# Sample cross-attention stepped through the prompt out-projection, and a fourth weight slot made of f32 temporaries

## The chip, the cores and the metric

The kernel runs on one Trainium2 chip, on all 8 cores, with one launch. Each core works alone on one prompt sequence and sixteen sample sequences; there is no exchange between cores. The metric is device microseconds of the slowest core.

## What is computed

A decoder of four layers is applied to 8 prompts of 2048 tokens and to 128 samples of 8 tokens. Every layer adds three terms to x, each from an RMS-normed x:

```python
for layer in range(DEPTH):
    x = x + (rg_block if layer % 2 == 0 else gla_block)(rmsnorm(x, norm_mix_g[layer]))
    x = x + cross_attn(rmsnorm(x, norm_xa_g[layer]), mem_k[layer], mem_v[layer], xa_wq[layer], xa_wo[layer])
    hid = rmsnorm(x, norm_mlp_g[layer]) @ mlp_w1[layer]
    x = x + jnp.square(jax.nn.relu(hid)) @ mlp_w2[layer]
```

The model width is 1024 and the MLP's inner width 4096. Cross-attention has 4 heads of 256 over 256 memory tokens: softmax of q k^T / 16, times v, then the projection `xa_wo`. A prompt's memory keys and values are computed once per layer (`mem_kv`) and are outputs too. Each sample has keys and values of its own, read from the caches `cache_mem_k` and `cache_mem_v` (256 x 1024 f32 each per layer and sample). The recurrent states of the mixers are outputs as well.

## The kernel before, in words

**Tiles.** x lies transposed in SBUF for the whole run: `xT` is 8 chunks of 128 features by 2176 tokens in f32, 2048 of the prompt and 128 of the core's sixteen samples. `xnT` (normed) and `actT` (input of an out-projection) have the same shape in bf16. The token axis is cut into five tiles, t = 0 to 3 of 512 prompt tokens and t = 4 of the 128 sample tokens (`TILES`, L23). Matmuls keep a 128x128 piece of weight and stream the tokens of a tile into one of 8 PSUM banks.

**Order and waits.** The program is written as one list of operations. Each names its engine and the cells that it reads and writes ("w0" is weight slot 0, "x3_1" is chunk 3 of tile 1). `_analyze` (L61) derives the waits: an operation waits for the last writer of each cell that it reads or writes and for the readers since then of each cell that it writes. Two writers of one cell are thus in order too, also where they write different halves of it. Each engine executes its own operations in the order of the list and stops at the first that has to wait. All matmuls go through the helper `MM` (L305), transposes through `TR` (L313), activations and copies of ScalarE through `ACT` (L282), and loads through `DMA` (L318).

**Weight stream.** Everything that is loaded per layer into a slot (8 KB per partition, 1 MB) comes through the class `WS` (L353), in the order of a list written by `build_plan`. All its loads are issued on POOL's queue, which is in order, and convert f32 to bf16 on the way. There are three slots (`NSLOT`), kept in a first-in, first-out free list. `_issue` puts loads in the list while a slot is free and fewer than `ahead` = 2 entries are issued and not consumed. It runs only inside `ws.next(tag)`, before and after the entry is consumed. `ws.release` puts a slot back; the next load into it then waits for the slot's last reader.

**Cross-attention** (`xa_block`, L1106). The norm is followed by the prompt's queries, scores and values for 4 heads by 5 tiles, software-pipelined in three steps s1, s2, s3; the samples' queries go to the tile `qs`. Then come the sixteen samples. For each, `ck` and `cv` are loaded into the two halves of one slot by two DMAs that both write the slot's cell. `make_kT` (L1016) transposes the keys on TensorE (16 transposes) and copies them out on VectorE and ScalarE. `attention_sample` (L1065) makes scores, their exponent, the sum and the weighted values (the last reads `cv`'s half on TensorE), and the division on VectorE. The loop emits `ws.next` and `make_kT` of sample s, then the attention of sample s-1, and then releases the slot of s-1. After the last sample, `out_proj` (L563) loops over the two halves of `xa_wo`, four output chunks of each, and the five tiles: 8 matmuls, and an add on VectorE into `xT`.

**MLP** (`mlp_block`, L1215). The norm of all five tiles is followed by 8 groups of 512 inner features by 5 tiles. `h_phase` makes relu(x W1) squared of a unit (32 matmuls), `y_phase` multiplies by the group's rows of W2 and adds into `xT` (32 matmuls, 8 adds), one unit behind. At the first tile of a group the last unit of the group before is finished first, since its two slots are needed for the new group's weights.

**Temporaries.** `tfp` holds nine f32 tiles of 516 columns, `tbp` six bf16 tiles of 1024 columns and in cross-attention two more.

Of the kernel before, what the change touches and what calls it, by code (L numbers as in the profile page):

```python
# [48 lines left out]
class Prog:  # L49
# [11 lines left out]
    def _analyze(self):  # L61
        last_w = {}
        readers = {}
        ops = self.ops
        for op in ops:
            deps = set()
            for c in op.reads:
                w = last_w.get(c)
                if w is not None:
                    deps.add(w)  # L70
            for c in op.writes:
                w = last_w.get(c)
                if w is not None:
                    deps.add(w)
                for r in readers.get(c, ()):
                    deps.add(r)
            deps.discard(op.idx)
            for c in op.reads:
                readers.setdefault(c, []).append(op.idx)
            for c in op.writes:  # L80
                last_w[c] = op.idx
                readers[c] = []
            dl = []
            for d in deps:
                dop = ops[d]
                if (not dop.dma) and (not op.dma) and dop.eng == "pe" and op.eng == "pe":
                    continue
                dl.append(d)
            op.deps = dl
            for d in dl:  # L90
                ops[d].signal = True
# [98 lines left out]
def build_program(stage=None):  # L190
# [4 lines left out]
    def enabled(kind, l=0):  # L195
        if kind == "memkv":
            return stage >= 1
        base = 2 + 3 * l
        return stage >= base + {"mix": 0, "xa": 1, "mlp": 2}[kind]
# [43 lines left out]
    with st:  # L243
        P = Prog(nc)

        def sb(name, shape, dt):
            return st.enter_context(nc.sbuf_tensor(name, list(shape), dt))
# [2 lines left out]
        xnT = sb("xnT", [128, NCH, NT], BF16)  # L250
        actT = sb("actT", [128, NCH, NT], BF16)
        slots = FreeList([(sb("wslot%d" % i, [128, 4096], BF16), "w%d" % i) for i in range(NSLOT)], "slots")
        tfp = FreeList([(sb("tf%d" % i, [128, 516], F32), "tf%d" % i) for i in range(N_TF)], "tf")
        tbp = FreeList([(sb("tb%d" % i, [128, 1024], BF16), "tb%d" % i) for i in range(N_TB)], "tb")
        banks = FreeList([(st.enter_context(nc.psum_tensor("ps%d" % i, [128, 512], F32)), "ps%d" % i)
                          for i in range(8)], "psum")
# [84 lines left out]
        def xcell(c, t):  # L341
            return "x%d_%d" % (c, t)
# [10 lines left out]
        class WS:  # L353
# [7 lines left out]
            def _issue(self, want=None):  # L361
                while (self.issued < len(self.plan) and slots.free
                       and self.issued - self.consumed < self.ahead):
                    tag, fn = self.plan[self.issued]
                    if tag.startswith("kvp") and tag != want:
                        break
                    slot = slots.get()
                    for (o, i, rd) in fn(slot[0]):
                        if isinstance(i, float):
                            MEMSET(o, i, [slot[1]])  # L370
                        else:
                            DMA("pool", o, i, rd, [slot[1]])
                    self.loaded[self.issued] = slot
                    self.issued += 1
# [30 lines left out]
        def build_plan():  # L405
            plan = []
            for l in range(DEPTH):
# [56 lines left out]
                for s in range(NSEQ_S):  # L464
                    if enabled("xa", l):
                        plan.append(("kvs%d_%d" % (l, s), kvs(s)))
                for hf in range(2):
                    if enabled("xa", l):
                        plan.append(("wo%d_%d" % (l, hf), piece_cols(xa_wo[l], hf * 512, 512)))
                for g in range(8):  # L470
                    if not enabled("mlp", l):
                        break
# [633 lines left out]
        def xa_block(l):  # L1106
# [87 lines left out]
            ws.release(kvslot)  # L1194
            tbp.put(kT[0])
            tbp.put(kT[1])
            pend = None
            for s in range(NSEQ_S + 1):
                cur = None
                if s < NSEQ_S:  # L1200
                    kvslot = ws.next("kvs%d_%d" % (l, s))
                    cur = (s, make_kT(kvslot), kvslot)
                if pend is not None:
                    ps_, pk_, pslot_ = pend
                    attention_sample(ps_, pk_, pslot_, qs, l)
                    ws.release(pslot_)
                    tbp.put(pk_[0])
                    tbp.put(pk_[1])
                pend = cur
            tbp.put(qs)  # L1210
            for x_ in extra:
                tbp.free.remove(x_)
            out_proj(["wo%d_0" % l, "wo%d_1" % l], actT, ALLA)

        def mlp_block(l):  # L1215
            norm_to_xn(PV_MLP + l * 8)
# [40 lines left out]

            prev = None
            for (g, t) in units:
                if t == 0 and prev is not None:  # L1260
                    y_phase(*prev)
                    prev = None
                hs = h_phase(g, t)
                if prev is not None:
                    y_phase(*prev)
                prev = (g, t, hs)
            y_phase(*prev)

        for l in range(DEPTH):
            if enabled("memkv"):  # L1270
                mem_kv_layer(l)
            if enabled("mix", l):
                if l % 2 == 0:
                    rg_block(l)
                else:
                    gla_block(l)
            if enabled("xa", l):
                xa_block(l)
            if enabled("mlp", l):
                mlp_block(l)  # L1280

        for t in range(len(TILES)):
            lo, n = tcols(t)
# [122 lines left out]
```

How the kernel before makes its waits and increments, by code:

```python
        def run(eng_name, eng):  # L127
            waited = {}
            for op in per_eng[eng_name]:
                need = {}
                if op.prewait is not None:
                    s, v = op.prewait
                    need[s] = max(need.get(s, 0), v)
                for d in op.deps:
                    dop = ops[d]
                    s, v = dop.sem, dop.val
                    if need.get(s, 0) < v:
                        need[s] = v
                for s, v in need.items():
                    if waited.get(s, 0) >= v:
                        continue
                    eng.wait_ge(s, v)
                    waited[s] = v
                ins = op.fn(eng)
                if op.dma:
                    ins.then_inc(op.sem, 16)
                elif op.signal:
                    ins.then_inc(op.sem, 1)
            if eng_name == "sp":
                for s, v in all_dma:
                    if waited.get(s, 0) < v:
                        eng.wait_ge(s, v)
```

## Time and profile before

| | us |
|---|---|
| two timed runs | 6520.63 and 6888.3, median 6704.47 |
| profiled execution, device time | 6516.65 |
| its span, first to last instruction of the slowest core (core 5) | 6515.1 |
| spans of the eight cores | 6486.0 to 6515.1 |
| mean granted TensorE clock | 0.800 to 0.806 of 2.4 GHz |

| engine, core 5 | busy us | share of the span | instructions |
|---|---|---|---|
| TensorE, matmul | 4522.9 | 69% | 24832 |
| TensorE, weight load | 2239.3 | 34% | 24832 |
| VectorE | 3121.2 | 48% | 5804 |
| ScalarE | 1963.4 | 30% | 3361 |
| GpSimd | 449.0 | 7% | 824 |

The profiled execution's 6516.65 us contain its span of 6515.1. A busy share is an average over the whole span; the stages have different limits, which the rows below show for one layer. PE is TensorE's matmul side, DVE VectorE, ACT ScalarE and POOL GpSimd, whose queue also issues the loads of the weight stream. PEclk is the granted clock of TensorE, 1.00 for 2.4 GHz and 0.50 for 1.2 GHz. DMA share is the mean busy share of the core's 16 DMA engines.

### The profile page before, as it was taken

How to read it: one execution, taken by the hardware profiler on the slowest of the kernel's cores; microseconds unless marked ns; L12 is line 12 of the kernel's file. 1: busy time of each engine (PE TensorE's matmuls, PEld its weight loads, DVE VectorE, ACT ScalarE, POOL GpSimd, SP SyncE). 2: the span in 40 equal slices, each digit the busy share in tenths (PEclk: the TensorE clock that was granted, in tenths of full speed). 3: DMA queues.
4: the chain of work that ended last, by engine and by line, in shares of the span. 5: the costliest groups of instructions: out<-in, count | busy, mean ns of one | idle time of the engine just before them, and what ended most of it. 6: DMA issues, size and time to landing. Idle time of an engine off the chain costs nothing.

```text
span 6515.1 us, 78608 instructions; the slowest of 8 cores (6486.0 to 6515.1 us)
## 1 busy us (share of the span) xinstructions
PE 4522.9 (69%) x24832; PEld 2239.3 (34%) x24832; DVE 3121.2 (48%) x5804; ACT 1963.4 (30%) x3361; POOL 449.0 (7%) x824
## 2 busy tenths in 40 slices
PE   5344939996554576699943366699954556939997
PEld 2111434443322233344411133344422223434443
DVE  2656625553433455355555655355434444625555
ACT  4655312113222233121155642211132222312113
POOL 1111010000000000000011101000000000010000
PEclk6766959998666688699977687799966667959997
DMA  6001171224112213512221014412332211162211
GB/s 123 7 7 25 20 121 28 40 33 68 27 38 42 43 21 61 89 27 40 40 32 11 10 25 72 78 27 39 51 57 43 39 30 32 20 110 34 38 29 62
DMA packets 286687, 283.22 MB, mean 43 GB/s; under 512 B 70176, under 2 KB 219072, under 8 KB 286288
## 3 DMA queue, kind: packets, MB, share of 16 engines
q0 software_dynamic: 229616, 210.47, 22.2%
q1 hardware_dynamic: 56672, 67.73, 3.4%
q8 instruction: 214, 3.51, 0.2%
q14 instruction: 185, 1.52, 0.1%
HBM read 452.89 MB, written 35.68 MB: 75 GB/s over the span
## 4 chain that ended last, share of the span: by engine, by line
PE 55%; DMA 18%; DVE 10%; issue 8%; ACT 7%; POOL 1%; SPq 1%; DVEq 0%; ACTq 0%; POOLq 0%
PE ps L305 54%; DMA Sfs<-st_S 4%; DMA wslot<-ck 4%; ACT tf L282 4%; DVE tf L292 4%; DMA wslot<-rg_w_in 2%; DMA wslot<-cv 2%; ACT L282 2%; ACT tb L282 1%; PE ps L313 1%; DMA wslot<-rg_w_a 1%; DVE Sb_p L292 1%; DVE Sfs L292 1%; DMA wslot<-gla_w_in 1%; DVE tf L781 1%
## 5 line engine op out<-in xcount | busy, mean ns | idle before, releaser
L305 PE MATMUL ps<-xnT,wslot 128*128 128x512 bf16 (+2 forms) x9040 | 1912.5, 372 | 2.1 <-DVE tf L292 2.1
L305 PE MATMUL ps<-tb,wslot 128*128 128x512 bf16 (+2 forms) x5536 | 1079.3, 350 | 584.3 <-POOL tb L296 389.8
L282 ACT ACTIVATE tb<-ps 128x512 bf16<-128x512 f32 (+3 forms) x1064 | 567.6, 543 | 2542.3 <-PE ps L305 1995.0
L305 PEld LDWEIGHTS ps<-xnT,wslot 128*128 128x128 bf16 (+1 forms) x9040 | 862.4, 104 | 989.5 <-issue 254.6
L285 DVE TENSOR_TENSOR xT<-xT,ps 128x512 f32<-128x512 f32 (+1 forms) x1600 | 941.2, 606 | 446.0 <-PE ps L305 419.8
L305 PEld LDWEIGHTS ps<-tb,wslot 128*128 128x128 bf16 x5536 | 494.2, 98 | 1140.2 <-issue 632.7
L285 DVE TENSOR_TENSOR tb<-tb 128x512 bf16<-128x512 bf16 (+1 forms) x640 | 244.9, 385 | 735.7 <-ACT tb L282 733.2
L305 PE MATMUL ps<-actT,wslot 128*128 128x512 bf16 (+1 forms) x2560 | 484.7, 353 | 4.6 <-DMA wslot<-xa_wo 4.6
L292 DVE SCALAR_TENSOR_TENSOR xnT<-xT,pv,tf 128x512 bf16<-128x512 f32 (+1 forms) x480 | 283.9, 666 | 236.1 <-ACT tf L282 236.1
L313 PE MATMUL ps<-identb,wslot 128*128 128x128 bf16 x1088 | 124.8, 303 | 346.7 <-DMA wslot<-cv 345.0
L282 ACT ACT_TABLE_LOAD x241 | 309.2, 1283 | 174.5 <-PE ps L305 157.4
L305 PE MATMUL ps<-tb 128*128 128x8 bf16 (+4 forms) x1480 | 200.5, 233 | 231.5 <-DVE tb L285 118.4
L305 PE MATMUL ps<-tb,ones_m 128*128 128x512 bf16 (+1 forms) x620 | 239.9, 445 | 148.7 <-ACT tb L282 139.8
L282 ACT ACTIVATE tb<-xT 128x512 bf16<-128x512 f32 (+1 forms) x460 | 221.3, 553 | 390.7 <-DVE xT L285 365.7
L282 ACT ACTIVATE tf<-ps,dv 128x512 f32<-128x512 f32 (+1 forms) x200 | 116.5, 622 | 698.5 <-PE ps L305 682.6
L305 PEld LDWEIGHTS ps<-actT,wslot 128*128 128x128 bf16 x2560 | 232.6, 99 | 256.8 <-issue 21.8
L1163 DVE RECIPROCAL tf<-ps 128x512 f32<-128x512 f32 x64 | 214.7, 3354 | 103.7 <-PE ps L305 103.7
L292 DVE SCALAR_TENSOR_TENSOR Sfs<-Sfs,tf,ps 128x256 f32<-128x256 f32 x128 | 61.5, 480 | 377.7 <-DMA Sfs<-st_S 289.9
L296 DVE COPY tb<-ps 128x512 bf16<-128x512 bf16 (+1 forms) x146 | 60.2, 417 | 364.2 <-PE ps L313 361.9
L313 PEld LDWEIGHTS ps<-identb,wslot 128*128 128x128 bf16 x1088 | 108.1, 140 | 353.2 <-issue 352.2
L292 DVE SCALAR_TENSOR_TENSOR Sb_p<-Sf_p,tf,ps 128x256 bf16<-128x256 f32 x256 | 122.0, 477 | 185.0 <-PE ps L305 182.4
L305 PE MATMUL ps<-wslot,xnT 128*128 128x256 bf16 x1088 | 206.2, 370 | 0.0
(150 smaller groups left out, 3603.7 us busy)
## 6 DMA issues: line engine op xcount, KB each, us to landing
wslot<-mlp_w POOLq DMA_DIRECT2D x64, 1024.0 KB, 8.2
wslot<-ck POOLq DMA_DIRECT2D x64, 512.0 KB, 7.3
wslot<-cv POOLq DMA_DIRECT2D x64, 512.0 KB, 6.1
Sfs<-st_S SPq DMA_DIRECT2D x128, 128.0 KB, 2.3
o_Ss<-Sfs SPq DMA_DIRECT2D x128, 128.0 KB, 1.7
tf<-xp SPq DMA_DIRECT2D x32, 256.0 KB, 14.2
wslot<-xa_wk POOLq DMA_DIRECT2D x8, 1024.0 KB, 8.4
wslot<-xa_wv POOLq DMA_DIRECT2D x8, 1024.0 KB, 11.3
```

What stands on the lines that cost most here:

```text
L282: P.add("act", lambda e: e.activation(out=out, in_=in_, func=func, **kw), reads, writes)
L285: P.add(eng, lambda e: e.tensor_tensor(out=out, in0=in0, in1=in1, op=op), reads, writes)
L292: P.add(eng, lambda e: e.scalar_tensor_tensor(out=out, in0=in0, scalar=scalar, in1=in1, op0=op0, op1=op1), reads, writes)
L296: P.add(eng, lambda e: e.tensor_copy(out=out, in_=in_), reads, writes)
L305: ins = e.matmul(o, lhsT=l, rhs=r, start=s1, stop=s2)
L313: ins = e.transpose(out=o, in_=i, identity=idn)
L781: P.add("dve", (lambda o, d0, d1, ini: (lambda e: e.tensor_tensor_scan(out=o, data0=d0, data1=d1, initial=ini, op0=ALU.mult, op1=ALU.add)) ...
L1163: P.add("dve", (lambda o, i: (lambda e: e.reciprocal(out=o, in_=i)))(rec[0][:, 0:n], bd[0][:, 0:n]), [bd[1]], [rec[1]])
```

## The change

The nine f32 temporaries become slices of one tensor `tfbig`, and the first four of them can serve together as a further slot "wx" of 4096 bf16 columns. `use_slot_x(True)` takes them out of `tfp` and adds the slot to the free list ahead of cross-attention; `use_slot_x(False)` undoes it behind the MLP. In `_analyze` the cell "wx" stands for the cells of the four temporaries. `_issue` takes the oldest free slot that the entry may use; "wx" is open to cross-attention and MLP entries alone.

In the plan, the two halves of `xa_wo` move from behind sample 15 to behind sample 1. In `xa_block` the sample loop becomes a generator. Two steps of it run first, then both `wo` halves are taken, and the out-projection runs tile by tile with its eight output chunks inside; behind every second chunk of a prompt tile the generator is stepped once. The sample tile t = 4 comes last. Both `wo` slots are released at the end. In the MLP, `h_phase` of a new group's first tile is emitted ahead of the last `y_phase` of the group before.

```diff
--- before.py
+++ after.py
@@ -62,6 +62,13 @@
         last_w = {}
         readers = {}
         ops = self.ops
+        al = getattr(self, "alias", {})
+        if al:
+            for op in ops:
+                if any(c in al for c in op.reads):
+                    op.reads = tuple(x for c in op.reads for x in al.get(c, (c,)))
+                if any(c in al for c in op.writes):
+                    op.writes = tuple(x for c in op.writes for x in al.get(c, (c,)))
         for op in ops:
             deps = set()
             for c in op.reads:
@@ -250,7 +257,21 @@
         xnT = sb("xnT", [128, NCH, NT], BF16)
         actT = sb("actT", [128, NCH, NT], BF16)
         slots = FreeList([(sb("wslot%d" % i, [128, 4096], BF16), "w%d" % i) for i in range(NSLOT)], "slots")
-        tfp = FreeList([(sb("tf%d" % i, [128, 516], F32), "tf%d" % i) for i in range(N_TF)], "tf")
+        tfbig = sb("tfbig", [128, N_TF * 516], F32)
+        tf_all = [(tfbig[:, i * 516:(i + 1) * 516], "tf%d" % i) for i in range(N_TF)]
+        tfp = FreeList(tf_all, "tf")
+        slot_x = (tfbig[:, 0:2048].bitcast(BF16), "wx")
+        P.alias = {"wx": ["tf0", "tf1", "tf2", "tf3"]}
+
+        def use_slot_x(on):
+            if on:
+                for it in tf_all[0:4]:
+                    tfp.free.remove(it)
+                slots.free.append(slot_x)
+            else:
+                slots.free.remove(slot_x)
+                for it in tf_all[0:4]:
+                    tfp.free.append(it)
         tbp = FreeList([(sb("tb%d" % i, [128, 1024], BF16), "tb%d" % i) for i in range(N_TB)], "tb")
         banks = FreeList([(st.enter_context(nc.psum_tensor("ps%d" % i, [128, 512], F32)), "ps%d" % i)
                           for i in range(8)], "psum")
@@ -364,7 +385,12 @@
                     tag, fn = self.plan[self.issued]
                     if tag.startswith("kvp") and tag != want:
                         break
-                    slot = slots.get()
+                    okx = tag.startswith(("kvp", "wq", "kvs", "wo", "w1_", "w2_"))
+                    cand = [x for x in slots.free if okx or x[1] != "wx"]
+                    if not cand:
+                        break
+                    slot = cand[0]
+                    slots.free.remove(slot)
                     for (o, i, rd) in fn(slot[0]):
                         if isinstance(i, float):
                             MEMSET(o, i, [slot[1]])
@@ -464,9 +490,10 @@
                 for s in range(NSEQ_S):
                     if enabled("xa", l):
                         plan.append(("kvs%d_%d" % (l, s), kvs(s)))
-                for hf in range(2):
-                    if enabled("xa", l):
-                        plan.append(("wo%d_%d" % (l, hf), piece_cols(xa_wo[l], hf * 512, 512)))
+                    if s == 1:
+                        for hf in range(2):
+                            if enabled("xa", l):
+                                plan.append(("wo%d_%d" % (l, hf), piece_cols(xa_wo[l], hf * 512, 512)))
                 for g in range(8):
                     if not enabled("mlp", l):
                         break
@@ -1194,23 +1221,50 @@
             ws.release(kvslot)
             tbp.put(kT[0])
             tbp.put(kT[1])
-            pend = None
-            for s in range(NSEQ_S + 1):
-                cur = None
-                if s < NSEQ_S:
-                    kvslot = ws.next("kvs%d_%d" % (l, s))
-                    cur = (s, make_kT(kvslot), kvslot)
-                if pend is not None:
-                    ps_, pk_, pslot_ = pend
-                    attention_sample(ps_, pk_, pslot_, qs, l)
-                    ws.release(pslot_)
-                    tbp.put(pk_[0])
-                    tbp.put(pk_[1])
-                pend = cur
+            def sample_iter():
+                pend = None
+                for s in range(NSEQ_S + 1):
+                    cur = None
+                    if s < NSEQ_S:
+                        kvslot = ws.next("kvs%d_%d" % (l, s))
+                        cur = (s, make_kT(kvslot), kvslot)
+                    if pend is not None:
+                        ps_, pk_, pslot_ = pend
+                        attention_sample(ps_, pk_, pslot_, qs, l)
+                        ws.release(pslot_)
+                        tbp.put(pk_[0])
+                        tbp.put(pk_[1])
+                    pend = cur
+                    yield
+
+            it = sample_iter()
+            next(it)
+            next(it)
+            so = [ws.next("wo%d_0" % l), ws.next("wo%d_1" % l)]
+            wov = [x[0][:, 0:4096].rearrange("p (k n) -> p k n", n=512) for x in so]
+            step = 0
+            for t in range(len(TILES)):
+                lo, n = tcols(t)
+                if t == len(TILES) - 1:
+                    for _ in it:
+                        pass
+                for oc in range(NCH):
+                    hf, oc4 = oc // 4, oc % 4
+                    bk = banks.get()
+                    MM([(bk[0][:, 0:n], wov[hf][:, k, oc4 * 128:(oc4 + 1) * 128], actT[:, k, lo:lo + n],
+                         k == 0, k == NCH - 1) for k in range(NCH)],
+                       [so[hf][1]] + ALLA(t), [bk[1]])
+                    TT(xT[:, oc, lo:lo + n], xT[:, oc, lo:lo + n], bk[0][:, 0:n], ALU.add,
+                       [bk[1], xcell(oc, t)], [xcell(oc, t)])
+                    banks.put(bk)
+                    step += 1
+                    if t < len(TILES) - 1 and step % 2 == 0:
+                        next(it, None)
+            ws.release(so[0])
+            ws.release(so[1])
             tbp.put(qs)
             for x_ in extra:
                 tbp.free.remove(x_)
-            out_proj(["wo%d_0" % l, "wo%d_1" % l], actT, ALLA)
 
         def mlp_block(l):
             norm_to_xn(PV_MLP + l * 8)
@@ -1257,9 +1311,6 @@
 
             prev = None
             for (g, t) in units:
-                if t == 0 and prev is not None:
-                    y_phase(*prev)
-                    prev = None
                 hs = h_phase(g, t)
                 if prev is not None:
                     y_phase(*prev)
@@ -1274,10 +1325,12 @@
                     rg_block(l)
                 else:
                     gla_block(l)
+            use_slot_x(True)
             if enabled("xa", l):
                 xa_block(l)
             if enabled("mlp", l):
                 mlp_block(l)
+            use_slot_x(False)
 
         for t in range(len(TILES)):
             lo, n = tcols(t)
```

## Rows read from the trace of the kernel before

**Rows 1.** The page, part 4: the chain that ended last, by line.

```profile
PE ps L305 54%; DMA Sfs<-st_S 4%; DMA wslot<-ck 4%; ACT tf L282 4%; DVE tf L292 4%; DMA wslot<-rg_w_in 2%; DMA wslot<-cv 2%; ACT L282 2%; ACT tb L282 1%; PE ps L313 1%; DMA wslot<-rg_w_a 1%; DVE Sb_p L292 1%; DVE Sfs L292 1%; DMA wslot<-gla_w_in 1%; DVE tf L781 1%
```

**Rows 2.** Windows of layer 1: length, busy us of each engine, clock, DMA share, GB/s.

```profile
2541.00:2688.00 147.00, 46.33 (x792) 44.20 (x792) 28.13 (x83) 20.98 (x48) 22.77 (x32) 0.51 0.71 117
2688.00:2700.00 12.00, 11.85 (x50) 5.15 (x51) 2.95 (x5) 0.63 (x1) 0.23 (x1) 0.78 1.14 198
2700.00:2751.00 51.00, 51.00 (x279) 24.75 (x277) 20.64 (x35) 4.16 (x7) 1.52 (x2) 1.00 0.13 22
...
2800.00:3247.00 447.00, 447.00 (x2451) 218.26 (x2450) 237.75 (x460) 79.14 (x151) 12.33 (x15) 1.00 0.23 36
```

**Rows 3.** Timeline of POOL, layer 1: start, us, instruction, idle before and releaser.

```profile
2542.41 0.70 POOL L318 DMA_DIRECT2D wslot<-ck  x1
...
2609.95 0.70 POOL L318 DMA_DIRECT2D wslot<-ck  x1 [0.68 <-PE ps L305]
2617.47 0.71 POOL L318 DMA_DIRECT2D wslot<-cv  x1 [6.82 <-DMA wslot<-ck]
2618.94 0.70 POOL L318 DMA_DIRECT2D wslot<-ck  x1 [0.76 <-PE ps L305]
...
2664.48 0.70 POOL L318 DMA_DIRECT2D wslot<-ck  x1 [0.69 <-PE ps L305]
```

**Rows 4.** Timeline of PE, one sample of layer 1.

```profile
2614.59 1.86 PE L313 MATMUL ps<-identb,wslot 128*128 128x128 bf16 x16 [5.19 <-DMA wslot<-cv]
...
2617.76 0.57 PE L305 MATMUL ps<-stout,wslot 128*128 128x8 bf16 x16
```

**Rows 5.** The chain in order of time (start us, us): layers 0, 1 (start alone), 3.

```profile
814.10 5.81 DMA wslot<-ck
...
964.77 62.25 PE ps L305 x324
...
2534.55 6.62 DMA wslot<-ck
...
5705.46 6.41 DMA wslot<-ck
...
5858.41 62.77 PE ps L305 x324
```

**Rows 6.** POOL timeline and DMA issues (median us to landing), prompt stages of layers 0, 1.

```profile
789.38 0.70 POOL L318 DMA_DIRECT2D wslot<-ck  x1 [23.72 <-PE ps L305]
795.91 0.71 POOL L318 DMA_DIRECT2D wslot<-cv  x1 [5.84 <-DMA wslot<-ck]
...
wslot<-cv POOLq DMA_DIRECT2D x1, 512.0 KB, 6.1
...
2509.96 0.70 POOL L318 DMA_DIRECT2D wslot<-ck  x1 [23.71 <-PE ps L305]
2515.65 0.71 POOL L318 DMA_DIRECT2D wslot<-cv  x1 [5.00 <-DMA wslot<-ck]
...
wslot<-cv POOLq DMA_DIRECT2D x1, 512.0 KB, 5.2
```

**Rows 7.** Timeline of PE: 512 and 128 columns; the first of the out-projection.

```profile
2527.27 3.62 PE L305 MATMUL ps<-xnT,wslot 128*128 128x512 bf16 x16
...
2532.89 1.06 PE L305 MATMUL ps<-xnT,wslot 128*128 128x128 bf16 x16
...
2688.15 3.15 PE L305 MATMUL ps<-actT,wslot 128*128 128x512 bf16 x7 [1.40 <-DMA wslot<-xa_wo]
```

**Rows 8.** DMA issues in layer 1's sample stage, then its MLP: KB, median us to landing.

```profile
wslot<-ck POOLq DMA_DIRECT2D x15, 512.0 KB, 7.4
wslot<-cv POOLq DMA_DIRECT2D x15, 512.0 KB, 6.3
...
wslot<-mlp_w POOLq DMA_DIRECT2D x13, 1024.0 KB, 8.2
```

**Rows 9.** Timeline of DVE at the end of the prompt part, layer 1.

```profile
2544.21 1.29 DVE L285 TENSOR_TENSOR actT<-ps,tf 128x512 bf16<-128x512 f32 x2
```

## Prediction

> **What bounds the kernel now.** I read the chain that ended last first. By line, over half of it is TensorE in the helper `MM`, and right behind come three kinds of weight and state loads, with the sample keys and values (`ck`, `cv`) at 4% and 2% [rows 1]. Next I cut layer 1 into stretches. The MLP is a full TensorE at a granted clock of 1.00 (447.00 of 447 us); the out-projection from 2700 us is the same; the sample cross-attention before it, 2541 to 2688, has TensorE busy 46.33 of 147 us at 0.51, that is at the lower of its two levels, 1.2 GHz, with the DMA engines 0.71 busy [rows 2]. So that stage waits for loads, and the change puts other TensorE work into it. The question is what sets its pace before and after.
>
> The queue that issues the loads shows it. Each sample has two loads into one slot, and both write the same cell name, so `cv` waits on POOL until `ck` has landed: `ck` issued at 2609.95, `cv` at 2617.47 (7.5 us), and the next `ck` at 2618.94 [rows 3]. That next `ck` waits for a slot, which comes free when the attention of the previous sample has read its values. In program order the transposes of sample s (`make_kT`) stand before the attention of s-1. So the loop is: load, transposes, attention of the previous sample, slot free, load. From the transposes (start 2614.59) to the `ck` behind the last value matmul (2617.76 + 0.57) are 4.35 us [rows 3, 4]. Before, three slots take part: one held for the pending sample, two turning in the loop. The loop is 7.5 + 6.3 (median of `cv` [rows 8]) + 4.35 and some 0.15 to start TensorE, 18.3 us, and carries two samples, 9.2 each; `ck` to `ck` on POOL is 9.4 on the mean (2542.41 to 2664.48, 13 steps [rows 3]). DMA latency in series is the limit, not bandwidth.
>
> Per layer, from the first `ck` that is waited for to the end of the out-projection: 964.77 + 62.25 - 814.10 = 212.9 us in layer 0, 215.7 in layer 3 [rows 5]. The middle layers lie around these and the mean is 214.3.
>
> **The change part by part.**
>
> *Slots in the interleaved stage.* There are four slots, but the plan now asks for both halves of `xa_wo` behind sample 1, and both are held to the end of the stage. That leaves two for samples. At `ws.next` of sample s, slot s-1 is still pending and both `wo` are held, so only s can be issued, and there is no slot for s+1. Sample s+1 is issued one call later, behind the attention of s-1. The loop of load, transposes and attention now carries one sample, not two. This is the step that decides.
>
> *The period P of one sample.* Only one load is in flight now, so durations are taken from lone loads in the prompt stage of before: `ck` issue to `cv` issue 6.53 us in layer 0 and 5.69 in layer 1, `cv` to landing 6.1 and 5.2 [rows 6]. The other two layers sit near the lower ones, so I take 5.9 and 5.5. Another 0.15 for TensorE to start. Then 4.35 from the transposes to the next issue. P = 15.9 us. Lower bound: 5.7 + 5.2 + 0.15 + 3.5 = 14.5, with the 16 transposes at the upper clock (1.06 in place of 1.86 us, [rows 4, 7]). Upper bound for lone loads: 6.5 + 6.1 + 0.15 + 4.35 = 17.1. If they land as the overlapping ones do (medians 7.4 and 6.3 [rows 8]), 7.9 + 6.3 + 4.5 = 18.7.
>
> *The out-projection inside it.* Two output chunks per call are 16 matmuls of 512 columns: 3.5 us at the upper clock, 16 x 0.43 = 6.9 at the lower (3.15 us for 7, less the 0.15 of drain [rows 7]). They start when the attention has been issued and run under the lone load, 11.5 us; even at 6.9 they end before the transposes are due, so they cost nothing and their 32 adds on VectorE neither. If that cover were gone they would cost up to 6.9 x 15 = 104 us a layer. Of the old 62 us they take off all but the tail.
>
> *Start.* Samples 0 and 1 now both land in the prompt stage, and `wo` half 0 is issued at the point where `ck` of sample 1 was, T0 (2534.55 in layer 1 [rows 5]). The last multiplies of the prompt part on VectorE end at 2545.5 [rows 9], 11 us after T0; the key copies queue behind these on VectorE. Two sets of transposes and copies and the attention of sample 0 then end near T0 + 15.0, an estimate; `ck` of sample 2 goes at T0 + 15.5. It meets the end of `wo` half 1, so I give this first turn 16.7.
>
> *End.* Twelve periods to `ck` of sample 15, one more (less 0.6) to the end of the attention of 14. Behind it stand 16 matmuls, the attention of 15 (2 us), 16 matmuls and the 64 narrow ones of the sample tile: 3.5 + 2 + 3.5 + 4.2 = 13 at the upper clock, 6.9 + 2 + 6.9 + 6.9 = 22.7 at the lower. In the trace of before the clock is still low at the start of such a run (mean 0.78 in its first 12 us [rows 2]), so bounds 16.5 and 22.7, and I take 19.
>
> *Sum.* 15.5 + 16.7 + 12P + (P - 0.6) + 19 = 50.6 + 13P = 257.3 us per layer, against 214.3: +43.0, four times: +172.
>
> *Fourth slot in the MLP, and the early h_phase.* TensorE is 100% busy there and a 1024 KB load lands in 8.2 us [rows 2, 8] while a group takes over 55 (447 / 8). Nothing waits, so the reorder has nothing to take: at most 1 us a layer, and no loss, since the next group's two weights have a whole group to arrive. The norm ahead of it has the same six square buffers and the same order behind the out-projection: 0. Next layer's `wk`, `wv` get the same slots, freed at the same points: 0. Five f32 temporaries instead of nine: in these stages one is held at a time: 0, bound 1 us a layer.
>
> *A rule weighed.* A lone 512 KB load lands in 5.2 us and a 1024 KB one in 8.2 [rows 6, 8]. The Trainium skill ("DMA: Bandwidth & Descriptors", Anatomy of one DMA) fits a fixed 2.0 us plus bytes over 436 GB/s. The trace bears the fixed part out (5.2 - 3.0 = 2.2) and not the rate: for the 1.05 MB that a load reads the rule has 4.4 us. With 4.4 the sum would be +63 us (6579), an estimate by that page; the measured rows are used instead.
>
> **Rivals.** (1) *Quick turns.* The interleaved matmuls keep TensorE at the upper clock and loads land at their quickest: P = 14.6, tail 16.5: 48.1 + 189.8 = 237.9, +23.6 a layer, 6611. For it: more TensorE work in the stage. Against: about 5 us of idle in each turn remain, and the stage stood at 0.51. The 2% line is crossed at P = 15.1. (2) *Contended loads.* All eight cores load at once; P = 18.7 gives 293.7, +79, 6834. Against: demand per core falls, and the lone loads were timed with all cores in the same stage too. (3) *The other side.* If two sample loads were in flight after all (a slot I count as held is free), the period stays 9.4: 50.6 + 122.2 = 172.8, -41.5 a layer, 6351: faster. It decides as soon as P is under 12.6, where 50.6 + 13P equals 214.3. Against: the free list, followed call by call, never has two slots there. (4) That the change doesn't do its work, the out-projection not hidden, needs the turn to wait for it; the slot is freed ahead of it, so I give it nothing of its own.
>
> **How the numbers follow.** The profiled execution took 6516.65 us (span 6515.1), near the faster of the two timed runs, 6520.63; the median 6704.47 lies between these and 6888.3, and I forecast against the former: 6516.65 + 172 = 6689. Chances: forecast 0.62 (own range P 14.9 to 17.1, 6625 to 6766), quick turns 0.20, contended 0.12, other side 0.06. A measurement of this kernel tells about 2%, that is 6647. Slower by over 2%: 0.55 of the forecast's 0.62 and 0.12, 0.67; within: 0.07 + 0.20 = 0.27; faster 0.06. Range 6600 to 6800.
>
> **What would show it.** On POOL, `ck` to `ck` in the stage near 16 us, each `ck` behind a matmul and none beside a `cv`; transposes waiting some 5 us for `cv`; `actT` matmuls between; a stage of about 257 us to the end of the out-projection; the MLP as full as now. Wrong, if `ck` to `ck` is under 12.6 us, if transposes never wait, or if the MLP gets shorter by over 5 us.

## The result, and the profile after

The change makes the kernel slower: the ratio of its time to that of the kernel before is 1.0263, with an interval of 1.0189 to 1.0338. The whole interval lies above 1, so it is slower; that it is slower by over 2% is likely and not quite shown. The median of all its 12 runs is 6764.73 us, against 6646.43 us for 10 runs of the kernel before. In many runs of either kernel the cores of a die run at a lower clock and take longer, so the ratios and times below leave such runs out, and where an experiment's profile has such a die the other die or the first layer is read. The profiled execution took 6673.34 us, 156.7 more than the 6516.65 of before, a ratio of 1.0240. The step-by-step sum had +172 us.

By line, the chain of waits after still has TensorE in `MM` first. Behind it the loads of `ck` and `cv` now stand four times, since some go to `wslot` and some to the slot made of temporaries (`tfbig`); together 8% against 6% in [rows 1].

```profile
PE ps L326 51%; DMA Sfs<-st_S 4%; ACT tfbig L303 4%; DVE tfbig L313 4%; DMA tfbig<-cv 2%; DMA wslot<-cv 2%; DMA tfbig<-ck 2%; DMA wslot<-ck 2%; PE ps L334 2%; DMA wslot<-rg_w_in 2%; ACT L303 2%; ACT tb L303 1%; DVE tfbig L1190 1%; DVE Sb_p L313 1%; DVE tfbig L808 1%
```

The windows of layer 1 on core 6, the slowest (length, busy us of PE, PEld, DVE, ACT, POOL, clock, DMA share, GB/s), answer to [rows 2]:

```profile
2577.00:2818.00 241.00, 130.56 (x1045) 73.31 (x1046) 51.54 (x114) 22.31 (x52) 21.41 (x30) 0.67 0.45 71
2605.00:2795.00 190.00, 103.48 (x793) 57.62 (x792) 34.45 (x84) 15.81 (x36) 16.86 (x24) 0.64 0.42 67
2818.00:2826.00 8.00, 8.00 (x92) 5.64 (x90) 4.12 (x13) 3.02 (x6) 1.87 (x3) 1.00 1.09 143
...
2877.00:3320.00 443.00, 443.00 (x2414) 215.65 (x2413) 235.16 (x453) 78.60 (x150) 11.58 (x14) 1.00 0.21 33
```

The sample stage with the out-projection in it, 2577 to 2818, is 241 us long where before the two together had some 210 (2541 to 2751). TensorE is busy for 130.56 of it, at a mean clock of 0.67, and the DMA share has fallen from 0.71 to 0.45. So nothing is full here: a chain in series sets the pace. The MLP is as full as before, 443.00 of 443 us at 1.00.

POOL's timeline in that stage (start, us, instruction, idle before it and its releaser), which answers to [rows 3], shows the chain:

```profile
2574.16 0.87 POOL L339 DMA_DIRECT2D wslot<-xa_wo  x1 [17.07 <-PE ps L326]
...
2589.34 0.70 POOL L339 DMA_DIRECT2D wslot<-ck  x1 [8.29 <-PE ps L326]
...
2605.60 0.70 POOL L339 DMA_DIRECT2D tfbig<-ck  x1 [9.81 <-PE ps L326]
...
2669.64 0.70 POOL L339 DMA_DIRECT2D tfbig<-ck  x1 [9.10 <-PE ps L326]
2675.51 0.71 POOL L339 DMA_DIRECT2D tfbig<-cv  x1 [5.17 <-DMA tfbig<-ck]
2685.90 0.70 POOL L339 DMA_DIRECT2D wslot<-ck  x1 [9.69 <-PE ps L326]
...
2795.44 0.70 POOL L339 DMA_DIRECT2D tfbig<-ck  x1 [9.04 <-PE ps L326]
```

`ck` at 2669.64, `cv` at 2675.51 when `ck` has landed, the next `ck` at 2685.90 when TensorE frees the slot. No `ck` is issued beside a `cv` any more. From 2605.60 to 2795.44 are 12 steps of 15.82 us, where the prediction read 9.4 in the kernel before. Over all cores and layers (the last eleven turns of each stage) it is 15.5 to 16.0 now and was 9.0 to 9.4 before, 9.1 on the mean. TensorE in one turn, answering to [rows 4]:

```profile
2681.20 1.87 PE L334 MATMUL ps<-identb,tfbig 128*128 128x128 bf16 x16 [5.85 <-DMA tfbig<-cv]
...
2684.47 0.57 PE L326 MATMUL ps<-stout,wslot 128*128 128x8 bf16 x16
2684.91 5.26 PE L326 MATMUL ps<-actT,wslot 128*128 128x512 bf16 x16
```

It waits 5.85 us for `cv`, transposes, ends the attention at 2685.04, and `ck` goes 0.9 us later. The out-projection's 16 matmuls (5.26 us) start as the slot is released and end at 2690.17, ahead of even the issue of the next `cv` (2691.73). The load itself has become quicker, as the DMA issues of 2600 to 2800 say (KB, median us to landing), against 7.4 and 6.3 in [rows 8]:

```profile
wslot<-ck POOLq DMA_DIRECT2D x6, 512.0 KB, 5.3
wslot<-cv POOLq DMA_DIRECT2D x6, 512.0 KB, 5.3
```

The stage per layer, from the issue of `wo` (T0) to the end of the out-projection, in POOL's timeline and in the chain, for layers 0 and 3:

```profile
815.45 0.87 POOL L339 DMA_DIRECT2D wslot<-xa_wo  x1 [18.16 <-PE ps L326]
...
5826.68 0.87 POOL L339 DMA_DIRECT2D wslot<-xa_wo  x1 [18.12 <-PE ps L326]
```

```profile
1055.85 9.15 PE ps L326 x105
...
6070.45 9.15 PE ps L326 x105
```

1055.85 + 9.15 - 815.45 = 249.6 us and 6070.45 + 9.15 - 5826.68 = 252.9, mean 251.2; before 214.3 [rows 5]. Four times 36.9 is 148 us of the 157; the other 9 were not traced.

### The profile page after: what moved, and what is told of

Same layout as the page of the kernel before. It is cut to its first block, busy times and chain, and to the rows that moved or that the text cites. A ratio compares the mean times of both kernels' runs of the same rounds, so it can differ in the third digit from the quotient of the medians.

```text
span 6671.7 us, 78588 instructions; the slowest of 8 cores (6644.0 to 6671.7 us)
## 1 busy us (share of the span) xinstructions
PE 4652.8 (70%) x24832; PEld 2262.8 (34%) x24832; DVE 3123.5 (47%) x5804; ACT 1957.6 (29%) x3361; POOL 449.2 (7%) x824
## 4 chain that ended last, share of the span: by engine, by line
PE 53%; DMA 19%; DVE 10%; issue 8%; ACT 7%; POOL 1%; SPq 1%; DVEq 0%; ACTq 0%; POOLq 0%
PE ps L326 51%; DMA Sfs<-st_S 4%; ACT tfbig L303 4%; DVE tfbig L313 4%; DMA tfbig<-cv 2%; DMA wslot<-cv 2%; DMA tfbig<-ck 2%; DMA wslot<-ck 2%; PE ps L334 2%; DMA wslot<-rg_w_in 2%; ACT L303 2%; ACT tb L303 1%; DVE tfbig L1190 1%; DVE Sb_p L313 1%; DVE tfbig L808 1%
## 5 line engine op out<-in xcount | busy, mean ns | idle before, releaser
L326 PE MATMUL ps<-tb,wslot 128*128 128x512 bf16 (+1 forms) x2912 | 598.5, 356 | 583.3 <-POOL tb L317 388.8
L326 PE MATMUL ps<-actT,wslot 128*128 128x512 bf16 (+1 forms) x2560 | 610.7, 408 | 0.0
L326 PEld LDWEIGHTS ps<-tb,wslot 128*128 128x128 bf16 x2912 | 262.3, 98 | 898.1 <-issue 632.1
L326 PE MATMUL ps<-tb,tfbig 128*128 128x512 bf16 (+2 forms) x2624 | 485.8, 343 | 0.0
L313 DVE SCALAR_TENSOR_TENSOR xnT<-xT,pv,tfbig 128x512 bf16<-128x512 f32 (+1 forms) x480 | 283.9, 666 | 235.0 <-ACT tfbig L303 235.0
L303 ACT ACTIVATE tfbig<-ps,dv 128x512 f32<-128x512 f32 (+1 forms) x200 | 116.3, 621 | 708.1 <-PE ps L326 693.0
L326 PEld LDWEIGHTS ps<-tb,tfbig 128*128 128x128 bf16 x2624 | 231.5, 98 | 241.6
L1190 DVE RECIPROCAL tfbig<-ps 128x512 f32<-128x512 f32 x64 | 214.7, 3355 | 104.4 <-PE ps L326 104.4
L313 DVE SCALAR_TENSOR_TENSOR Sfs<-Sfs,tfbig,ps 128x256 f32<-128x256 f32 x128 | 61.5, 480 | 382.6 <-DMA Sfs<-st_S 277.3
L313 DVE SCALAR_TENSOR_TENSOR Sb_p<-Sf_p,tfbig,ps 128x256 bf16<-128x256 f32 x256 | 122.0, 477 | 185.9 <-PE ps L326 184.0
```

The source lines that it names most:

```text
L303: P.add("act", lambda e: e.activation(out=out, in_=in_, func=func, **kw), reads, writes)
L313: P.add(eng, lambda e: e.scalar_tensor_tensor(out=out, in0=in0, scalar=scalar, in1=in1, op0=op0, op1=op1), reads, writes)
L326: ins = e.matmul(o, lhsT=l, rhs=r, start=s1, stop=s2)
L1190: P.add("dve", (lambda o, i: (lambda e: e.reciprocal(out=o, in_=i)))(rec[0][:, 0:n], bd[0][:, 0:n]), [bd[1]], [rec[1]])
```

## The experiments

Most are one edit away from the changed kernel or from the kernel before. They take apart three things: how many slots are left to the samples, the order of `ck` and `cv` on POOL, and the interleaving itself.

**1. The change without its interleaving.** Fourth slot and new MLP order stay; the sample loop, the plan's place of `xa_wo` and `out_proj` are those of before.

```diff
-            it = sample_iter()
...
+            for s in range(NSEQ_S + 1):
...
+            out_proj(["wo%d_0" % l, "wo%d_1" % l], actT, ALLA)
```

> The change without its interleaving: fourth slot and early h_phase stay, the out-projection runs behind the samples as before. Slot theory (the loss comes from two slots for samples in the interleaved stage): samples have four slots here, two of them ahead, so the stage is set by POOL's order of ck and cv, about 8.6 us per sample instead of 9.4; 14 samples by 0.8 us by 4 layers, some 45 us less than before, ratio to before 0.993. Rival (the borrowed temporaries or the MLP order cost the time): slower than before by over 100 us.

Cores 0 to 3 are read. Two of their spans:

```profile
core 0: 6445.8 us, clock 0.806
...
core 3: 6423.4 us, clock 0.806
```

The four spans have a mean of 6444.6 us; the same cores had 6486.0 to 6507.0, mean 6495.8, in the kernel before. That is 51 us less, where 45 were expected. In layer 0 of core 1 `ck` to `ck` is (928.88 - 830.22) / 11 = 8.97 us, a little over the 8.6 expected:

```profile
830.22 0.71 POOL L339 DMA_DIRECT2D wslot<-ck  x1
...
928.88 0.70 POOL L339 DMA_DIRECT2D wslot<-ck  x1
```

The kernel before has (940.28 - 831.12) / 12 = 9.10 us on that core and layer, so a turn became shorter by 0.1 us only: 14 turns in four layers make some 7 of the 51 us. Most of the rest can be put down to one sample less in the stage. With the fourth slot it is `ck` of sample 2 that is issued at 813.23, about where before has `ck` of sample 1 (815.78), and a turn of 9 us in each layer is 36 us. So 45 came near 51 for another reason than the one expected.

The borrowed temporaries and the fourth slot do no harm and bring a little by themselves. The loss lies in what this run takes back: the interleaving, and `xa_wo` loaded behind sample 1 and held.

**2. The old MLP order.**

```diff
             for (g, t) in units:
+                if t == 0 and prev is not None:
+                    y_phase(*prev)
+                    prev = None
                 hs = h_phase(g, t)
```

> The changed kernel with the old order at the first tile of an MLP group. Slot theory: MLP stretch of 471 to 475 us per layer as in both kernels, span within 10 us of the changed kernel's 6650 to 6670. Rival (the MLP order is part of the loss or hides a gain): MLP stretch changes by over 5 us per layer.

It took 6669.03 us in one run. The MLP of layer 0 on core 5, from the last matmuls of the norm to the first transposes of the next layer, first with the old order and then in the changed kernel:

```profile
1085.53 1.51 PE L326 MATMUL ps<-tb,ones_m 128*128 128x128 bf16 x8 [1.96 <-ACT tb L303]
...
1560.64 2.23 PE L334 MATMUL ps<-identf,tfbig 128*128 128x128 f32 x16 [1.13 <-DVE tfbig L309]
```

```profile
1083.61 1.51 PE L326 MATMUL ps<-tb,ones_m 128*128 128x128 bf16 x8 [1.96 <-ACT tb L303]
...
1558.73 2.23 PE L334 MATMUL ps<-identf,tfbig 128*128 128x128 f32 x16 [1.13 <-DVE tfbig L309]
```

475.1 us both times: in this layer the reorder changes nothing, and the whole time (6669.03 against 6673.34) agrees.

**3. `xa_wo` kept out of the slots.** `xnT` is idle between the last query matmul and the MLP's norm, so the two halves are loaded into its chunks 0 to 3 and the samples have all four slots. The interleaving stays.

```diff
+        wo_home = []
+        for i in range(2):
+            wo_home.append((xnT[:, 2 * i:2 * i + 2, :].rearrange("p c n -> p (c n)")[:, 0:4096], "wy%d" % i))
+            P.alias["wy%d" % i] = ["n%d_%d" % (c, t) for c in (2 * i, 2 * i + 1) for t in range(5)]
...
+                    if tag.startswith("wo"):
+                        slot = wo_home[int(tag[-1])]
...
-            ws.release(so[0])
-            ws.release(so[1])
```

> The changed kernel with one edit: the two xa_wo halves are loaded into xnT, which is free in that stage, so samples have all four slots; the interleaving stays. Slot theory: ck to ck falls from 15.7 to about 8.6 us, the stage from about 250 to some 160 us, 52 us per layer under the kernel before: about 6310 us, ratio to before 0.968. Rival (the interleaving itself slows the samples: the chunks stand between the samples on TensorE, the adds between the copies on VectorE): ck to ck stays near 15 us and the ratio over 1.02.

Two runs took 6307.55 and 6309.06 us; the fastest of before on the same chip 6514.14, a ratio of 0.968. This is the experiment that decides: chunks, adds and their order are those of the changed kernel, and the time falls by 365 us with two more slots. POOL, core 1, layer 0:

```profile
812.37 0.72 POOL L344 DMA_DIRECT2D wslot<-ck  x1
831.59 0.71 POOL L344 DMA_DIRECT2D wslot<-cv  x1 [18.51 <-DMA wslot<-ck]
...
885.50 0.71 POOL L344 DMA_DIRECT2D wslot<-cv  x1 [7.60 <-DMA wslot<-ck]
886.21 0.71 POOL L344 DMA_DIRECT2D tfbig<-ck  x1
894.39 0.71 POOL L344 DMA_DIRECT2D tfbig<-cv  x1 [7.48 <-DMA tfbig<-ck]
895.09 0.70 POOL L344 DMA_DIRECT2D wslot<-ck  x1
```

`cv` and the next `ck` are again issued together (885.50, 886.21), and `ck` to `ck` is 8.9 us here, 9.0 over the last eleven turns. It is now `ck`'s landing that holds up `cv` (7.48 us idle), not the slot. The first `ck` of the stage (812.37) landed only some 19 us later, since it was issued right behind both halves of `xa_wo`.

**4. Cells of their own for `ck` and `cv`.** Still two slots for samples, as in the changed kernel.

```diff
-                        return [(ok, ck[l, s].rearrange("(b p) n -> p b n", p=128), []),
-                                (ov, cv[l, s].rearrange("(b p) n -> p b n", p=128), [])]
+                        return [(ok, ck[l, s].rearrange("(b p) n -> p b n", p=128), [], "k"),
+                                (ov, cv[l, s].rearrange("(b p) n -> p b n", p=128), [], "v")]
...
-                         identb[:]) for q in range(4)], [slot[1], "identb"], [bt[1]])
+                         identb[:]) for q in range(4)], [slot[1] + kc_, "identb"], [bt[1]])
```

> The changed kernel with one edit: ck and cv write cells of their own, so cv no longer waits on POOL for ck to land; still one sample in flight. Slot theory with the loop as I read it (load, transposes, attention in series): the two loads overlap, about 8 us instead of 11.5, period 12 us, stage about 206 us, ratio to before 0.995. Rival (the DMA engines' rate or contention between cores sets the load): both together take as long as one after the other, period stays near 15.7, ratio 1.024.

The fastest run took 6322.97 us, 0.971 of the 6514.14 of before, and the period is (959.56 - 841.58) / 12 = 9.8 us, not 12. Core 1, one turn:

```profile
890.03 0.70 POOL L342 DMA_DIRECT2D wslot<-ck  x1 [8.44 <-PE ps L329]
...
890.71 0.71 POOL L342 DMA_DIRECT2D wslot<-cv  x1
...
896.24 1.05 PE L337 MATMUL ps<-identb,wslot 128*128 128x128 bf16 x16 [1.60 <-DMA wslot<-ck]
...
899.01 0.54 PE L329 MATMUL ps<-stout,tfbig 128*128 128x8 bf16 x16
...
900.10 0.70 POOL L342 DMA_DIRECT2D tfbig<-ck  x1 [8.68 <-PE ps L329]
```

```profile
wslot<-ck POOLq DMA_DIRECT2D x6, 512.0 KB, 5.7
wslot<-cv POOLq DMA_DIRECT2D x6, 512.0 KB, 7.9
```

`cv` follows `ck` after 0.7 us. The transposes start at 896.24, released by `ck` alone, while `cv` is still under way until about 898.6. My expectation had kept `cv` in the loop. But the attention behind the transposes of sample s is that of s-1, whose values came a turn earlier. With cells of their own the loop is 6.2 us from the issue of `ck` to the transposes, 3.3 of TensorE and 0.5 to the next issue: 10.1 here. So the chain is the forecast one without `cv`: 6.2 us of load in place of 8. The part behind it is shorter too, 3.3 + 0.5 = 3.9 us against 4.7 in the changed kernel, in part since the transposes of most turns run at the upper clock (1.05 us against 1.87).

**5. The changed kernel without the bursts.** All samples are finished before the first chunk; both `xa_wo` slots are still held from sample 1 on.

```diff
             step = 0
+            for _ in it:
+                pass
             for t in range(len(TILES)):
```

> The changed kernel, but all samples are finished before the first chunk of the out-projection; the two xa_wo slots are still held from sample 1 on. If the matmul bursts are hidden, as forecast, the period stays 15.6 to 15.7 us without them, and the 32 prompt chunks (256 matmuls of 512 columns, 55 us, less some 10 us that the tail had already) come on top: 44 us per layer, about 6845 us. Rival (the bursts lengthen each turn): the period falls below 15 us and the total stays under 6780.

No whole time can be compared; cores 0 to 3 are read, and layer 0 of core 3. The first matmul of the MLP comes at 1131.67, and in the changed kernel on the same core at 1084.02: 48 us later, 44 expected. The spans of cores 0 to 3 are 6855.1 to 6866.2 us, on the mean 211 more than in the changed kernel, where the 6845 expected stood for 172 more. TensorE and POOL there:

```profile
872.46 0.57 PE L326 MATMUL ps<-stout,tfbig 128*128 128x8 bf16 x16
884.94 1.86 PE L334 MATMUL ps<-identb,tfbig 128*128 128x128 bf16 x16 [11.90 <-DMA tfbig<-cv]
```

```profile
842.49 0.70 POOL L339 DMA_DIRECT2D tfbig<-ck  x1 [9.01 <-PE ps L326]
...
1030.64 0.70 POOL L339 DMA_DIRECT2D tfbig<-ck  x1 [9.13 <-PE ps L326]
```

(1030.64 - 842.49) / 12 = 15.68 us; the changed kernel has (1031.34 - 843.18) / 12 = 15.68 us on the same core and layer. TensorE waits 11.90 us for `cv` without the bursts and some 6 with them, and the period is the same. The bursts are free, and the held slots alone make the slow turn.

**6. The cells alone, on the kernel before.** Three slots, no interleaving, old MLP order, with the edit of experiment 4.

> The kernel before with the one edit of the cells: ck and cv no longer wait for each other; three slots, no interleaving, old MLP order. If the chain ck, cv sets the pace of before, two loads per loop of two samples overlap and the stage is then set by what the DMA engines move, 6.2 to 6.8 us per sample instead of 9.4: 14 x 2.8 = 39 us per layer, about 6365 us, ratio 0.976. If the slots set it, 9.4 stays and the ratio is 1.00.

The fastest run took 6361.49 us against 6513.63, a ratio of 0.977. Layer 0 of core 3, window 830 to 920:

```profile
830.00:920.00 90.00, 41.02 (x685) 38.40 (x686) 20.10 (x68) 17.24 (x40) 18.03 (x25) 0.50 1.07 171
```

The DMA engines are full (1.07 of their time by packets, 171 GB/s), and the last 11 turns take (899.11 - 827.87) / 11 = 6.5 us each, while TensorE is busy 41 of 90 us at the lower clock. Each `ck` still waits on POOL for a slot, mostly 4 to 6 us, since the loads now take 8.1 and 10.9 us to land. This edit alone brings 152 us, about what the change loses.

**7. Both edits on the changed kernel.** `xa_wo` in `xnT` and cells of their own.

> Both edits on the changed kernel: xa_wo in xnT and cells of their own for ck and cv. Neither a slot nor POOL's order holds a load back, so the DMA engines or TensorE (1.9 + 2.1 + 3.5 to 6.9 us of work a turn) set the period: 6.6 to 7.5 us. Stage of some 135 to 150 us, 65 to 75 us per layer under before, 6220 to 6260 us, ratio 0.958. If contention between the cores were the limit, as the rival has it, it stays at the 8.9 us of the run with xa_wo in xnT, about 6300.

6182.57 us in the fastest run, below the 6220 to 6260 expected. Core 3, layer 0: the window 840 to 920, two `ck` issues eight turns apart, and the DMA issues of the window.

```profile
840.00:920.00 80.00, 63.96 (x748) 39.79 (x747) 30.41 (x79) 13.22 (x33) 14.88 (x21) 0.98 1.07 166
```

```profile
853.86 0.70 POOL L347 DMA_DIRECT2D wslot<-ck  x1 [6.83 <-PE ps L334]
...
909.56 0.70 POOL L347 DMA_DIRECT2D wslot<-ck  x1 [5.56 <-PE ps L334]
```

```profile
wslot<-ck POOLq DMA_DIRECT2D x8, 512.0 KB, 10.1
wslot<-cv POOLq DMA_DIRECT2D x8, 512.0 KB, 12.5
```

The turn is 6.96 us here; over the last eleven turns of the stage it is 7.2 to 7.7 on the eight cores. A single load takes 10 to 12 us now and TensorE never waits for one: enough are in flight. It is busy 64 of the 80 us at 0.98 of full clock, the 16 matmuls of a turn take 3.61 us and its transposes 1.06, and of the 16 us left 15.4 are waits for ScalarE, which makes the exponent (1.4 us once a turn). So TensorE's own order sets the turn now, with the DMA engines at 1.07 beside it.

**8. Three slots for the samples.** `xa_wo` in `xnT`, interleaving, but no fourth slot and the old MLP order.

> The interleaving alone with xa_wo in xnT and only the old three slots for samples (no slot out of temporaries, old MLP order). The slot theory gives a curve: two slots 15.7 us a sample (the changed kernel), four slots 8.9 (xa_wo in xnT). With three the loop carries two samples again, 9.4 us as in before; stage some 165 us, about 6345 us. Rival (what helped was xa_wo's early arrival or its place, not the number of slots): as with four slots, 8.9 and 6307, or as with two, 15.7.

Ratio 0.9838 (0.9752 to 0.9924), so it is faster than before, though not surely by 2%; 6380.33 us, where 6345 was expected; seven cores lie at 6325.0 to 6365.8 and core 6 at 6378.8. The period on core 1:

```profile
848.71 0.70 POOL L344 DMA_DIRECT2D wslot<-ck  x1 [0.82 <-PE ps L331]
...
948.09 0.70 POOL L344 DMA_DIRECT2D wslot<-ck  x1
```

(948.09 - 848.71) / 11 = 9.03 us, against 9.02 with four slots on the same core and layer. The step from two to three slots is worth 6.7 us a turn, from three to four nothing: from three on it is POOL's order of `ck` and `cv` that holds, as in experiment 3. What the fourth slot gives is again one more sample loaded ahead of the stage: the first load of the MLP is issued at 957.55 here and at 948.38 in experiment 3, 9.2 us a layer, and the spans of core 1 differ by 35.7 us.

By its period this run can't tell the number of slots from the place of `xa_wo`, since three slots do as well as four. Experiments 3 and 5 tell them apart from the other side: `xa_wo` arrives early in both, and only where it takes slots is the turn 15.7 us. `xa_wo` in `xnT` with two slots for samples was not run.

**9. The best version again.**

> The best version once more (xa_wo in xnT, cells of their own for ck and cv), for an interval: 6170 to 6200 us, ratio to before 0.949.

Ratio 0.9482, interval 0.9448 to 0.9517, 6178.65 us the fastest. It is faster than both kernels.

| kernel | slots for samples | `cv` waits for `ck` | interleaved | `ck` to `ck`, us | time, us |
|---|---|---|---|---|---|
| before | 3 | yes | no | 9.1 (9.4 in the rows of the prediction) | 6516.65 |
| the change | 2 | yes | yes | 15.8 | 6673.34 |
| 5 | 2 | yes | no | 15.7 | 211 more than the change (cores 0 to 3) |
| 1 | 4 | yes | no | 9.0 | 51 less than before (cores 0 to 3) |
| 3 | 4 | yes | yes | 9.0 | 6307.55 |
| 8 | 3 | yes | yes | 9.0 | 6380.33 |
| 4 | 2 | no | yes | 9.8 | 6322.97 |
| 6 | 3 | no | no | 6.5 | 6361.49 |
| 7 and 9 | 4 | no | yes | 7.0 to 7.7 | 6178.65 |

## Why the prediction was right, and where it was not

*The slots and the loop.* Right, and shown: two more slots with nothing else changed take the period from 15.8 to 9.0 and turn +157 us into -207 (experiment 3); holding the slots without the bursts keeps 15.7 (experiment 5).

*What bounds the kernel before.* Half right. The prediction let the slot loop carry two samples, 18.3 us, 9.2 each, and said that the next `ck` waits for a slot. In its own rows that wait is 0.76 us and the one for `ck` to land 6.82 [rows 3]. POOL's order alone gives 9.0 where four slots are free (experiment 1), so the two limits lie 0.2 us apart, and that 9.2 fits the measured period was in part luck. Nothing in the sum hangs on it.

*The period P.* 15.9 forecast, 15.8 measured. Its parts: `ck` to `cv` issue 5.9 and 5.87, `cv` to the transposes 5.65 and 5.69, transposes to the next issue 4.35 and 4.70, in the turn shown, which is 16.3 long. The lone loads of the prompt stage [rows 6] were the right stand-in, and the overlapped ones of [rows 8] were not.

*The start.* `ck` of sample 2 at T0 + 15.5 forecast and + 15.2 measured, of sample 3 at + 32.2 and + 31.4.

*The end.* This is the term of the sum that was mis-sized. I took 19 us behind the attention of sample 14 with bounds 16.5 and 22.7; it is 2818.03 + 7.19 - 2811.89 = 13.3, outside the bounds and near what the prediction has for the upper clock (its four parts add up to 13.2, not 13):

```profile
2811.32 0.57 PE L326 MATMUL ps<-stout,wslot 128*128 128x8 bf16 x16
2811.74 4.99 PE L326 MATMUL ps<-actT,wslot 128*128 128x512 bf16 x16
...
2818.03 7.19 PE L326 MATMUL ps<-actT,wslot 128*128 128x512 bf16 x80
```

The 16 matmuls take 4.99 us in place of 6.9, the next 16 and the sample tile run at the upper clock (80 matmuls in 7.19 us). I had taken the lower level to last longer than it does: of the 13 bursts between 2604 and 2800 none takes the full 6.9 us of the lower level; they take 4.89 to 6.47, so part of each runs at the upper one. This is 5.7 us a layer. With 1.8 from the start and the periods, and 1.2 lost in a last turn that was longer, the 257.3 of the sum become the 251.1 measured in layer 1, 25 us over four layers.

*MLP, temporaries, next layer's weights at nothing.* Right as far as read: experiment 2 for the MLP order (0 us in one layer), experiment 1 for the temporaries (no loss); the next layer's weights were not read by themselves.

*The rule weighed.* The Trainium skill ("DMA: Bandwidth & Descriptors", Anatomy of one DMA) would have had 4.4 us a load, and the sum +63. The loads of the stage, now one at a time, landed in 5.3 us each, so the rows of before were the ones to use.

*The base: the step that failed.* It is the last one, "I forecast against the former: 6516.65 + 172 = 6689". The sum is a difference, +172 us or 2.64% of the profiled execution, and the measured ratio is 1.0263. But the kernel before was on record with a median of 6704.47 us, from two runs 368 us apart, and 6689 is some 15 us under that: as a time set against that base it says no change, or a little faster, and the kernel got slower by 2.6%. 6516.65 was a sound base for the profiled execution (6673.34, 16 us under 6689) and not for the medians of all runs, which are 6646.43 for before and 6764.73 for the change; these lie 118 us apart. So the cost was forecast well and the time was put on a base that the reader of the median doesn't have. A ratio, 1.026, was what the sum could say. That it comes so near 1.0263 is luck in part: the sum had each layer 6 us too long, and 9 us of the measured difference lie outside its terms.

*The rivals.* Quick turns (P = 14.6) did not come: the transposes still ran at the lower clock, 1.87 us, in the stage read. That rival's short tail did: 13.3 us, even less than its 16.5. Contended loads did not come either, with 5.3 us each. The other side needed a second load in flight; experiment 3 brings that condition about, and the time then, 6308 us, is 43 under the 6351 worked out.

## What to carry to other kernels

Work put between loads hides only if the buffers that it holds are not those that let the loads run ahead: count, at each point of the loop, how many loads can be in flight after the change, and write down the chain from a load's issue to the slot's release. If that chain carries one item, its whole latency is the period. Look also for waits that come from how buffers are named: two DMAs into two halves of one buffer under one name run one after the other, and here that edit alone brings 152 us. Last, look for memory that is idle in just this stage before spending a slot.

## What the runs showed of the hardware

Two loads of one core, issued 0.7 us apart, are done sooner than one after the other, though each takes longer: alone each landed in 5.3 us and the pair took 5.3 + 0.5 + 5.3 us, together they took 5.7 and 7.9, and both had landed after 8.6 (experiment 4). With the DMA engines at 1.07 the two loads of a sample take 8.1 and 10.9 us at a turn of 6.5 (experiment 6), 10.1 and 12.5 at a turn of 7.0 (experiment 7). Two `xa_wo` halves in front make the first `ck` take some 19 us (experiment 3).

TensorE's clock in the interleaved stage changes within a turn. In the changed kernel (core 6, layer 1) the bursts of 16 matmuls took 4.89 to 6.47 us, between the 3.5 of the upper clock and the 6.9 of the lower, and the transposes behind each wait of 5.35 to 8.37 us for `cv` took 1.86 to 1.87 us, the time of the lower clock; in experiment 7, without such waits, the clock is 0.98 and they take 1.06. The Trainium skill says the same of a loop that waits for its loads ("TensorE: Matmul & The Clock Gate", HAM oscillation): the gate closes in every wait and each turn starts cold. This trace agrees, with the 1.87 us behind every wait. In the changed kernel the slow bursts cost nothing, since they are hidden; the slow transposes are on the chain. From the start of the transposes to the end of the attention are 3.84 us in the turn shown and 3.31 in that of experiment 4, so the lower clock costs some 0.5 us a turn, an estimate of 28 us in 13 turns and four layers. In experiment 7 about 2.5 us of TensorE's time a turn come back (3.61 for 5.26 in the burst, 1.06 for 1.87 in the transposes).
